# A transformer block on eight cores: five stages reordered by one step, and the weight casts begun later

## The chip, the cores and the metric

One Trainium2 chip, all eight cores. Each core has TensorE (PE), VectorE (DVE), ScalarE (ACT), GpSimd (POOL) and SyncE (SP, which here only issues transfers). Each engine works through its own instructions in order; semaphores tie the engines together. The metric is the device time in microseconds of the slowest core. Two cores share one of four batch items: each computes the output of one half of the tokens (one of them with the token order reversed), and reads the other half for the state of the backward scan.

## The reference

A block with adaptive norms over 4096 latent and 256 context tokens of width 1024. Two token mixers run side by side: gated linear attention (GLA) over row order and an mLSTM over column order, each forward and backward over the tokens. Their outputs are gated and projected; then comes a SwiGLU feed-forward.

```python
u = _modulate(_rms_norm(x, norm1_g[i]), sh1, sc1)              # norm of all tokens
# GLA, each direction: S_t = diag(a_t) S_{t-1} + k_t^T v_t, o_t = q_t S_t
b = jnp.cumsum(gc, axis=2)                                     # gc = log_sigmoid(z) / 16
q_dec = qc * jnp.exp(b)
scores = jnp.einsum('bhld,bhmd->bhlm', q_dec, kc * jnp.exp(-b))
o = scores @ vc + q_dec @ s
s_new = exp(b_last) * s + (kc * jnp.exp(b_last - b))^T @ vc
# mLSTM, each direction: C_t = f_t C_{t-1} + i_t v_t k_t^T, h_t = C_t q_t / max(|n_t . q_t|, 1)
qk = silu(conv3(concat(q, k)))                                 # before the mLSTM scan
y_gla = head_rms_norm(o) * silu(g);  y_m = head_rms_norm(h) * sigmoid(og)
y = gate_gla * (y_gla @ w_br_gla) + gate_m * (y_m @ w_br_mlstm)
x = x + g1 * (y @ w_out);  x = x + g2 * swiglu(norm2(x))
```

## The kernel before, in words

The program is one list of stages. In each, small functions named after what they do and the engine they issue to (`n_act`, `scan_dve`, `kf_pe`) are called by a loop in program order, and this order is the order of each engine's queue. `done(name, key)` raises a semaphore at the end of an instruction, `when(name, key)` is what another engine waits for. PSUM banks are handed out by a `Ring`, whose `take` makes TensorE wait for the reader of the bank's last contents. A barrier of all engines (`fence`) ends each stage.

1. Modulation (0 to 107 us). The shift and scale rows.
2. First GLA pass (107 to 409). Tiles of 128 tokens, n = 0 to 15 of the other half and 16, 17 of the context. The norm of a tile (`norm(n)`) is: SP loads 512 KB into one of two buffers `xs`; ScalarE squares and sums (L312), then Ln and Exp for the inverse root (L314, L316); VectorE scales (L321); GpSimd adds the shift and writes bf16 (L329); SP issues the transpose into `uTo`, two stores to `u_cols` and the load of tile n+2. A group is four tiles (512 tokens). For each, `lr_pe` (L358) makes the small projections, and for each of four heads `z_pe`, `k_pe`, then `out_act` (Exp L407, Ln L411, and the decay's Exp L449 once the scan is there), `out_dve` (scan L464, carry L466), and the product of key and decay `key_dve` (L479). One norm of the next group is called between `out_dve` and `key_dve` of each head. At the end, from 362.7, one block of large products (L498, L506) gives the backward state and the context's state.
3. Own-half GLA pass (409 to 724). The same with tiles 18 to 33: norms of four tiles, then per group `lr_pe`, per head `qk_pe` (L591, 16 matmuls), two scans (L624, L626), four exponentials (L608, L609), the exp and ln of the next head, the backward state of the last group (`back`: L678, L688, L700), four products (L635 to L642), and one norm of the next group; after the four heads the value products of the group's four tiles in one block (L655).
4. GLA forward part (724 to 948). 16 tiles: gate (L805, L813, L817), scores (L785, L793, L796), output products (L837 to L839), state (L849, L862, L827), and the output's norm (`y_act` L872, L874; `y_dve` L880, L886) and store. All PSUM banks are one ring. `fw_tokens` issues 12 transposes for a strip of 512 tokens after every fourth tile. `fw_load` brings value tile and backward state of tile t+2.
5. mLSTM gates and backward pass (948 to 1360). 8 groups of two chunks and the context: values (L1201) scaled for both directions (ScalarE L1216, VectorE L1231), key convolution (L1135, L1178 on), state (L1262, L1280), and in each step two rows of the adaLN weights, loaded by `late_sp` (L1306) and added up by `late_dve` (L1313).
6. mLSTM forward part (1360 to 1716). 16 chunks: output gate (`ogate_pe` L1467, tanh L1484, two GpSimd steps L1488, L1490), query convolution (L1414, L1438), scores (L1451, L1460), outputs (`out_pe`), `ratio_dve` (L1532 to L1538), state, `h_act` (L1569, L1573, L1575), `h_dve` (L1580), and the output product `y_dve` (L1585, L1591).
7. Merge and feed-forward (1716 to 2524). L1694, L1727, L1845, L1849, L1868.

The weights of stage 7 are cast from float32 to bf16 in DRAM by 38 transfers that GpSimd issues: `cast_pool(1)` takes the next of a list of 8 branch weights and 2 output weights (1024 KB written each), 22 feed-forward inputs (512 KB) and 6 feed-forward outputs (five of 1024 KB, one of 512 KB). Before, one is issued for each group of stage 2, each head of stage 3, each tile of stage 4 and, as far as any is left, each step of stages 5 and 6.

## Time and profile before

| | us |
|---|---|
| three runs | 2522.3, 2608.1, 2646.2; median 2608.1 |
| profiled execution, time | 2525.1 |
| its span, slowest core | 2524.0 |
| first GLA pass to its last head / its large products | 107 to 362 / 362 to 409 |
| own-half GLA pass | 409 to 724 |
| GLA forward part | 724 to 948 |
| mLSTM gates, backward pass | 948 to 1360 |
| mLSTM forward part | 1360 to 1716 |
| merge / feed-forward | 1716 to 2030 / 2030 to 2524 |

The spans of the eight cores lie between 2474.9 and 2524.0 us. Over the whole span TensorE is busy 64%, VectorE 37%, ScalarE 30%, GpSimd 18%. The profile of one execution is read by stage: the windows give the busy time of each engine in a stretch, the granted clock of TensorE as a share of full speed and the mean busy share of the 16 transfer engines. The timeline gives single instructions in order of time, with the idle time of the engine before each in brackets and what ended it. The chain of waits follows the execution back from its last instruction. SPq, POOLq and the like are the queues that issue.

### The profile page before, as it was taken

The page shows a single profiled execution, that of the slowest core. Times are in us where ns is not written, and L with a number is a line of the kernel's source. Part 1 is how long each engine was busy: PE and PEld are TensorE (multiplying, and loading weights), DVE is VectorE, ACT ScalarE, POOL GpSimd, SP SyncE. Part 2 cuts the span into 40 slices and gives each one's busy share as a digit, 9 for nine tenths or more (in the row PEclk, how much of TensorE's full clock was granted, in tenths as well). Part 3 has the DMA queues.
Part 4 walks back from the last instruction along what each step waited for, and adds up shares of the span by engine and source line. Part 5 has one row for each costly group of instructions (what it writes and reads, how often), then busy time and mean ns, then how long its engine had stood idle before and what let it go on. Part 6 is the DMA issues. An engine that isn't in the chain of part 4 may idle for free.

```text
span 2524.0 us, 26391 instructions; the slowest of 8 cores (2474.9 to 2524.0 us)
## 1 busy us (share of the span) xinstructions
PE 1623.3 (64%) x8031; PEld 780.6 (31%) x8031; DVE 944.2 (37%) x1715; ACT 767.3 (30%) x1528; POOL 455.8 (18%) x312
## 2 busy tenths in 40 slices
PE   4322344646845522756665666647999649999998
PEld 0101122212323311323232444423444324444443
DVE  0233331557533322555553544541333502322223
ACT  0132331545524421423231444441233201211121
...
GB/s 213 63 131 128 93 67 66 113 130 145 135 152 125 130 124 147 122 164 149 163 160 148 94 109 102 102 59 280 112 123 140 184 196 17 67 34 51 37 31 51
DMA packets 323010, 293.79 MB, mean 116 GB/s; under 512 B 254642, under 2 KB 256082, under 8 KB 318486
## 3 DMA queue, kind: packets, MB, share of 16 engines
...
## 4 chain that ended last, share of the span: by engine, by line
PE 47%; DMA 13%; DVE 13%; ACT 9%; issue 8%; SPq 6%; POOL 1%; another core or an unknown queue 1%; DVEq 0%; ACTq 0%; POOLq 0%
PE ps L1694 9%; PE ps L1845 6%; PE ps L1868 6%; PE ps L1849 6%; PE ps L1201 3%; PE ps L1727 2%; DMA sb_sgl<-s_gla 2%; DMA sb_uTo<-sb_utm 2%; DMA sb_waL<-w_ada 2%; PE ps L1508 2%; DVE sb_tp L464 2%; SPq L770 1%; PE ps L498 1%; DMA sb_wa<-w_ada 1%; ACT sb_njk L312 1%
## 5 line engine op out<-in xcount | busy, mean ns | idle before, releaser
L1694 PE MATMUL ps<-sb_Y,sb_X 128*128 128x512 bf16 x1024 | 226.9, 383 | 34.8 <-DMA sb_Y<-u_cols 32.2
L1845 PE MATMUL ps<-sb_u2T,sb_X 128*128 128x512 bf16 x704 | 167.7, 381 | 53.3 <-DMA sb_u2T<-u_scr 53.3
L1849 PE MATMUL ps<-sb_u2T,sb_X 128*128 128x512 bf16 x704 | 166.3, 379 | 0.0
L1859 DVE TENSOR_TENSOR sb_hT<-sb_Y,ps 128x512 bf16<-128x512 f32 x88 | 60.5, 687 | 263.8 <-PE ps L1849 224.8
L1868 PE MATMUL ps<-sb_Y,sb_hT 128*128 128x512 bf16 x704 | 152.6, 379 | 4.6 <-DVE sb_hT L1859 4.6
L1694 PEld LDWEIGHTS ps<-sb_Y,sb_X 128*128 128x128 bf16 x1024 | 101.0, 99 | 158.6 <-issue 40.4
L1201 PE MATMUL ps<-sb_wkv,sb_uTg 128*128 128x512 bf16 x544 | 134.5, 411 | 0.0
L1854 ACT ACTIVATE sb_Y<-ps 128x512 f32<-128x512 f32 x88 | 52.2, 597 | 229.3 <-PE ps L1845 229.3
L358 PE MATMUL ps<-sb_uTo,sb_wlr 128*112 128x512 bf16 (+1 forms) x40 | 16.4, 591 | 161.5 <-DMA sb_uTo<-sb_utm 161.5
L1845 PEld LDWEIGHTS ps<-sb_u2T,sb_X 128*128 128x128 bf16 x704 | 69.2, 98 | 137.5 <-issue 55.4
L1216 ACT ACTIVATE sb_vtf<-ps,sb_wk 128x256 bf16<-128x256 f32 x128 | 53.0, 470 | 181.3 <-PE ps L1201 181.3
L1262 PE MATMUL ps<-sb_vtb,sb_kT 128*128 128x256 bf16 x136 | 28.0, 324 | 112.4 <-DVE sb_vtb L1231 100.6
L1868 PEld LDWEIGHTS ps<-sb_Y,sb_hT 128*128 128x128 bf16 x704 | 68.6, 98 | 88.6 <-issue 6.5
L1849 PEld LDWEIGHTS ps<-sb_u2T,sb_X 128*128 128x128 bf16 x704 | 68.9, 98 | 83.2 <-issue 0.3
L329 POOL TENSOR_TENSOR sb_utm<-sb_xs,sb_SH 128x1024 bf16<-128x1024 f32 x18 | 42.1, 2338 | 275.9 <-DVE sb_xs L321 275.9
L1414 PE MATMUL ps<-sb_uTg,sb_wqo 128*128 128x272 bf16 x256 | 53.9, 383 | 54.0 <-ACT sb_th L1484 35.2
L329 POOL TENSOR_TENSOR sb_ub<-sb_xs,sb_SH 128x1024 bf16<-128x1024 f32 x16 | 43.2, 2697 | 247.9 <-DVE sb_xs L321 247.9
L1135 PE MATMUL ps<-sb_uTg,sb_wkv 128*128 128x512 bf16 (+1 forms) x288 | 63.3, 382 | 32.4 <-DMA sb_wkv<-w_mlstm 32.4
L837 PE MATMUL ps<-sb_SH,sb_Pg 128*128 128x256 bf16 x64 | 22.1, 345 | 92.8 <-DMA sb_sgl<-s_gla 77.0
L321 DVE SCALAR_TENSOR_TENSOR sb_xs<-sb_xs,sb_nsm,sb_MS 128x1024 f32<-128x1024 f32 x34 | 49.2, 1448 | 80.7 <-ACT sb_nsm L316 80.7
L655 PE MATMUL ps<-sb_wv,sb_uTi 128*128 128x512 bf16 x256 | 68.6, 436 | 15.8 <-DVE sb_QK L640 15.8
L1201 PEld LDWEIGHTS ps<-sb_wkv,sb_uTg 128*128 128x128 bf16 x544 | 55.9, 105 | 71.8 <-issue 19.3
...
## 6 DMA issues: line engine op xcount, KB each, us to landing
sb_xs<-x SPq DMA_DIRECT2D x32, 512.0 KB, 5.1
sb_waL<-w_ada SPq DMA_DIRECT2D x32, 512.0 KB, 5.6
w_ffn_in_b<-w_ffn_in POOLq DMA_DIRECT2D x22, 512.0 KB, 6.6
sb_X<-w_ffn_in_b SPq DMA_DIRECT2D x22, 512.0 KB, 6.1
w_branch_b<-w_branch POOLq DMA_DIRECT2D x8, 1024.0 KB, 9.5
...
```

The costliest lines, as they stand in the source:

```text
L329: pool.tensor_tensor(out=dst[n][0], in0=xs[n % 2][:], in1=SH[s][:], op=ALU.add).then_inc(*done("n_u", n))
L655: mm = pe.matmul(pb[:, :], lhsT=uTo[gi % 2][:, kc, j * 128:(j + 1) * 128], rhs=wv[:, kc, half * 512:(half + 1) * 512], start=(kc == 0), st ...
L1135: mm = pe.matmul(pb[:, 0:N], lhsT=wkv[:, kc, ci * 128:(ci + 1) * 128], rhs=uTg[b][:, kc, 31:31 + N], start=(kc == 0), stop=(kc == 7))
L1201: mm = pe.matmul(pb[:, :], lhsT=uTg[x_ % 2][:, kc, c0:c0 + 128], rhs=wkv[:, kc, 512 + half * 512:1024 + half * 512], start=(kc == 0), stop ...
L1216: a_ = act.activation(out=vtf[n_ % 3][:, h * 256:(h + 1) * 256], in_=pb[:, (h % 2) * 256:(h % 2) * 256 + 256], func=AF.Copy, scale=weight( ...
L1414: mm = pe.matmul(pb[:, 0:272], lhsT=wqo[:, kc, ci * 128:(ci + 1) * 128], rhs=uwin(b)[:, kc, :, 0:34], start=(kc == 0), stop=(kc == 7))
L1694: mm = pe.matmul(pb[:, :], lhsT=wbr[j][:, w, kc, :], rhs=rhs[:, kc, :], start=(kc == 0), stop=(kc == 7))
L1845: mm = pe.matmul(pa[:, :], lhsT=wfi[fc][:, kc, 0, :], rhs=u2T[s % 2][:, kc, :], start=(kc == 0), stop=(kc == 7))
L1849: mm = pe.matmul(pb[:, :], lhsT=wfi[fc][:, kc, 1, :], rhs=u2T[s % 2][:, kc, :], start=(kc == 0), stop=(kc == 7))
L1854: act.activation(out=sa_[n_ % 2], in_=pa[:, :], func=AF.Silu).then_inc(*done("f_sa", (s, fc)))
L1859: dve.tensor_tensor(out=hT[:, fc, :], in0=sa_[n_ % 2], in1=pb[:, :], op=ALU.mult).then_inc(*done("f_h", (s, fc)))
L1868: mm = pe.matmul(pb[:, :], lhsT=hT[:, fc, (t % 4) * 128:(t % 4) * 128 + 128], rhs=wfo[:, fc, half * 512:(half + 1) * 512], start=(fc == 0) ...
```

## The change

Stage 2: the input buffer of the norms' squares and the buffers of own-half tiles live through stages 2 to 4. The shift is added by VectorE instead of GpSimd. `norm(k)` advances k steps; a step is ScalarE's part of tile n and VectorE's and SP's parts of tile n-1. `out_act` is cut in two: Exp and Ln, and later `decay_act`. The loop issues Exp, Ln and scan of the next head ahead of decay and product of this one; it norms two tiles a head for the first four heads, then one, up to tile 21. There are three transposed group buffers in place of two.

Stage 3: the same order; the values of one tile are computed with each head. `z_head` and the scan of the next group's first head stand at the end of a group. Stage 4: the output product and store of tile t-1 follow the state update of tile t; the outputs have four banks of their own; three transposes of the next strip are issued with each tile. Stage 5: for half of each tile ScalarE does the second value scaling too; the adaLN rows are loaded one step ahead. Stage 6: one VectorE instruction in `y_dve` replaces the two GpSimd steps, and `y_dve` of chunk i-1 stands before `out_pe` and `ratio_dve` of chunk i. No cast is issued in stages 2 and 3: 16 are issued in stage 4 (10 of 1024 KB), 17 in stage 5 and 5 in stage 6.

```diff
-        def n_pool(n):
-            s = 1 if order[n] < 0 else 0
-            pool.wait_ge(*when("n_x", n))
+            dve.wait_ge(*when("n_x", n))
             if n > 2:
-                pool.wait_ge(*when("ld_uT%d" % (n % 3), n - 3))
-                pool.wait_ge(*when("st_u%d" % (n % 3), n - 3))
-            pool.tensor_tensor(out=dst[n][0], in0=xs[n % 2][:], in1=SH[s][:], op=ALU.add).then_inc(*done("n_u", n))
+                dve.wait_ge(*when("ld_uT%d" % (n % 3), n - 3))
+                dve.wait_ge(*when("st_u%d" % (n % 3), n - 3))
+            dve.tensor_tensor(out=dst[n][0], in0=xs[n % 2][:], in1=SH[s][:], op=ALU.add).then_inc(*done("n_u", n))
...
+        def norm(k):
+            for _ in range(k):
+                n = normed[0]
+                if n < 34:
+                    n_act(n)
+                if 0 < n < 35:
+                    n_dve(n - 1), n_sp(n - 1)
+                    if n + 1 < 34:
+                        n_sp_load(n + 1)
+                normed[0] += 1
...
-            for gi in range(5):
-                lr_pe(gi, u), lr_act(gi), lr_dve(gi), lr_sp(gi)
-                cast_pool(1)
...
-                    out_act(gi, h, d), out_dve(gi, h, d)
-                    if x_ < nn:
-                        norm(n_next + x_)
-                    key_dve(gi, h, d), key_sp(gi, h, d)
+            z_unit(0), out_act(*units[0]), out_dve(*units[0])
+            for x_, (gi, h, d) in enumerate(units):
+                if x_ + 1 < len(units):
+                    z_unit(x_ + 1)
+                if d == 1:
+                    k_pe(gi, h)
+                if x_ + 1 < len(units):
+                    out_act(*units[x_ + 1]), out_dve(*units[x_ + 1])
+                decay_act(gi, h, d), key_dve(gi, h, d), key_sp(gi, h, d)
+                norm(2 if x_ < 4 else 1 if normed[0] < 22 else 0)
...
+            z_head(5, 0), scan_dve(5, 0)
+            for x_, (gi, h) in enumerate(heads):
+                if x_ + 1 < len(heads) and h < 3:
+                    z_head(gi, h + 1)
+                qk_pe(gi, h)
+                exp_act(gi, h, 0), exp_act(gi, h, 1)
+                if x_ + 1 < len(heads) and h < 3:
+                    scan_dve(gi, h + 1)
+                if gi > 5:
+                    back(gi - 1, 3 - h)
+                mul_dve(gi, h), kb_sp(gi, h)
+                v_pe(gi, 3 - h), v_act(gi, 3 - h), v_sp(gi, 3 - h)
+                norm(1)
+                if h == 3 and gi < 8:
+                    z_head(gi + 1, 0), scan_dve(gi + 1, 0)
...
-            ring = Ring(ps, pe, when)
+            ring = Ring(ps[4:8], pe, when)
+            oring = Ring(ps[0:4], pe, when)
...
-                y_act(t), y_dve(t), y_sp(t)
+                if t > 0:
+                    y_dve(t - 1), y_sp(t - 1)
+                y_act(t)
                 if t + 2 < 16:
                     fw_load(t + 2)
-                if t % 4 == 3 and t // 4 + 2 < 4:
-                    fw_tokens(t // 4 + 2)
+                if t // 4 + 1 < 4:
+                    fw_tokens(t // 4 + 1, [t % 4])
                 cast_pool(1)
...
+                            if half == 1:
+                                for h in (2, 3):
+                                    a_ = act.activation(out=vtb[n_ % 4][:, h * 256:(h + 1) * 256], ..., func=AF.Copy, scale=weight(wk, wx, 1, h, ck, j))
...
+                    if i == 0:
+                        late_sp(0), late_sp(1)
                     for _ in range(2):
-                        if n_late < 32:
-                            late_sp(n_late), late_dve(n_late)
+                        if i > 0 and n_late < 32:
+                            late_dve(n_late)
                             n_late += 1
+                    for n_ in (n_late, n_late + 1):
+                        if i > 0 and n_ < 32:
+                            late_sp(n_)
                     cast_pool(1)
...
                 def y_dve(i):
+                    dve.wait_ge(*when("m_th", (i, 1)))
+                    dve.scalar_tensor_tensor(out=th[i % 2][:], in0=th[i % 2][:], scalar=1.0, in1=mnorm[:], op0=ALU.add, op1=ALU.mult).then_inc(*done("m_gg", i))
...
-                    ogate_pe(i), ogate_act(i), ogate_pool(i)
+                    ogate_pe(i), ogate_act(i)
...
+                    if i > 0:
+                        y_dve(i - 1), y_sp(i - 1)
                     out_pe(i), ratio_dve(i)
...
-                    h_act(i), h_dve(i), y_dve(i), y_sp(i)
+                    h_act(i), h_dve(i)
```

VectorE's queue in the first GLA pass, end of one group and start of the next, before (`sb_tp` is the scan, `sb_kt` the key product, `sb_xs` the norm's scaling, `sb_lrs` the projection's split):

```order
L464 SCALAR_TENSOR_TENSOR sb_tp<-sb_ts,sb_carry,sb_zz 128x512
L466 TENSOR_TENSOR sb_carry<-sb_tp,sb_ts 128x1
L321 SCALAR_TENSOR_TENSOR sb_xs<-sb_xs,sb_nsm,sb_MS 128x1024
L479 TENSOR_TENSOR sb_kt<-ps,sb_tE 128x512
L381 TENSOR_TENSOR sb_lrs<-ps,sb_lrs 32x512
L464 SCALAR_TENSOR_TENSOR sb_tp<-sb_ts,sb_carry,sb_zz 128x512
```

The same place now:

```order
L494 TENSOR_TENSOR sb_kt<-ps,sb_tE 128x512
L328 SCALAR_TENSOR_TENSOR sb_xs<-sb_xs,sb_nsm,sb_MS 128x1024
L333 TENSOR_TENSOR sb_utm<-sb_xs,sb_SH 128x1024
L328 SCALAR_TENSOR_TENSOR sb_xs<-sb_xs,sb_nsm,sb_MS 128x1024
L333 TENSOR_TENSOR sb_utm<-sb_xs,sb_SH 128x1024
L392 TENSOR_TENSOR sb_lrs<-ps,sb_lrs 32x512
L479 SCALAR_TENSOR_TENSOR sb_tp<-sb_ts,sb_carry,sb_zz 128x512
L481 TENSOR_TENSOR sb_carry<-sb_tp,sb_ts 128x1
L494 TENSOR_TENSOR sb_kt<-ps,sb_tE 128x512
```

The addition of the shift (into `sb_utm`) stands behind each scaling, two tiles come between heads, and the scan of the next group's first head comes ahead of the product of this group's last.

VectorE's queue at the end of the first own-half group, before (`sb_QK` are the four products, `sb_totb` the scan's totals, `sb_R` the state):

```order
L642 TENSOR_TENSOR sb_QK<-ps,sb_tE 128x512
L321 SCALAR_TENSOR_TENSOR sb_xs<-sb_xs,sb_nsm,sb_MS 128x1024
L381 TENSOR_TENSOR sb_lrs<-ps,sb_lrs 32x512
L624 SCALAR_TENSOR_TENSOR sb_tp<-sb_rsm,sb_ts 128x512
L626 SCALAR_TENSOR_TENSOR sb_tp<-sb_ts,sb_rsm 128x512
L628 TENSOR_TENSOR sb_totb<-sb_tp,sb_ts 128x4
L700 SCALAR_TENSOR_TENSOR sb_R<-sb_R,sb_dec,ps 128x256 x4
```

The same place now:

```order
L656 TENSOR_TENSOR sb_QK<-ps,sb_tE 128x512
L328 SCALAR_TENSOR_TENSOR sb_xs<-sb_xs,sb_nsm,sb_MS 128x1024
L333 TENSOR_TENSOR sb_ub<-sb_xs,sb_SH 128x1024
L392 TENSOR_TENSOR sb_lrs<-ps,sb_lrs 32x512
L638 SCALAR_TENSOR_TENSOR sb_tp<-sb_rsm,sb_ts 128x512
L640 SCALAR_TENSOR_TENSOR sb_tp<-sb_ts,sb_rsm 128x512
L642 TENSOR_TENSOR sb_totb<-sb_tp,sb_ts 128x4
L638 SCALAR_TENSOR_TENSOR sb_tp<-sb_rsm,sb_ts 128x512
```

The norm that feeds the next group's projection stands right before it, and that head's scans follow at once.

VectorE's queue in the mLSTM forward part, an odd chunk up to its ratio, before (`sb_qa` the query convolution, `sb_Pm` the masked scores, `sb_rr` the ratio):

```order
L1438 SCALAR_TENSOR_TENSOR sb_qa<-ps,sb_vpp,sb_qa 128x256
L1440 SCALAR_TENSOR_TENSOR sb_qa<-ps,sb_vpp,sb_qa 128x256
L1438 SCALAR_TENSOR_TENSOR sb_qa<-ps,sb_vpp,sb_qa 128x256
L1440 SCALAR_TENSOR_TENSOR sb_qa<-ps,sb_vpp,sb_qa 128x256
L1460 TENSOR_TENSOR sb_Pm<-ps,sb_mk 128x512 x4
L1532 COPY sb_rr<-ps 128x8
```

The same place now (`sb_th` the gate, `sb_myb` the output of the chunk before):

```order
L1480 SCALAR_TENSOR_TENSOR sb_qa<-ps,sb_vpp,sb_qa 128x256
L1482 SCALAR_TENSOR_TENSOR sb_qa<-ps,sb_vpp,sb_qa 128x256
L1480 SCALAR_TENSOR_TENSOR sb_qa<-ps,sb_vpp,sb_qa 128x256
L1482 SCALAR_TENSOR_TENSOR sb_qa<-ps,sb_vpp,sb_qa 128x256
L1502 TENSOR_TENSOR sb_Pm<-ps,sb_mk 128x512 x4
L1621 SCALAR_TENSOR_TENSOR sb_th<-sb_th,sb_mnorm 128x1024
L1623 RECIPROCAL sb_ssq<-sb_ssq 128x4
L1629 SCALAR_TENSOR_TENSOR sb_myb<-sb_hf,sb_ssq,sb_th 128x256 x4
L1568 COPY sb_rr<-ps 128x8
```

Three rows, the output of the chunk before, stand between the masked scores and the ratio; they followed the state's update of their own chunk before.

## Rows read from the trace of the kernel before

**Rows 1.** Windows: stretch, length; busy PE, PEld, DVE, ACT, POOL; clock, DMA share, GB/s.

```profile
149.00:199.00 50.00, 14.36 (x44) 5.73 (x44) 19.32 (x17) 16.85 (x32) 9.83 (x5) 0.60 0.52 118
409.00:446.00 37.00, 0.00 (x0) 0.00 (x0) 9.18 (x6) 6.47 (x16) 9.82 (x5) 0.52 0.66 124
523.00:585.00 62.00, 43.39 (x159) 18.14 (x160) 42.46 (x49) 33.55 (x67) 23.53 (x12) 0.80 0.62 139
724.00:948.00 224.00, 112.77 (x628) 65.01 (x628) 75.61 (x186) 93.58 (x208) 78.84 (x57) 0.74 0.66 129
1096.00:1319.00 223.00, 143.59 (x720) 67.76 (x718) 122.37 (x273) 76.81 (x162) 22.61 (x22) 0.82 0.54 155
1380.00:1716.00 336.00, 198.50 (x1609) 130.47 (x1606) 160.77 (x418) 144.85 (x327) 120.73 (x77) 0.77 0.40 96
```

**Rows 2.** Timeline of the first norms: start, duration, engine, line, what.

```profile
121.21 1.33 SPq L337 DMA_TRANSPOSE sb_uTo<-sb_utm  x1
...
123.89 0.50 SPq L307 DMA_DIRECT2D sb_xs<-x  x1
...
128.56 1.06 ACT L312 ACTIVATE sb_njk<-sb_xs 128x1024 bf16<-128x1024 f32 x1 [9.59 <-DMA sb_xs<-x]
```

**Rows 3.** Timeline of two heads of the first GLA pass.

```profile
207.89 1.28 DVE L464 TENSOR_TENSOR_SCAN sb_tp<-sb_ts,sb_carry,sb_zz 128x512 f32<-128x512 f32 x1 [2.48 <-ACT sb_ts L411]
...
209.86 1.04 ACT L312 ACTIVATE sb_njk<-sb_xs 128x1024 bf16<-128x1024 f32 x1
...
211.77 1.28 DVE L321 SCALAR_TENSOR_TENSOR sb_xs<-sb_xs,sb_nsm,sb_MS 128x1024 f32<-128x1024 f32 x1 [2.34 <-ACT sb_nsm L316]
212.35 0.72 ACT L411 ACTIVATE sb_ts<-sb_te,sb_cvals 128x512 f32<-128x512 f32 x1
213.09 0.69 DVE L479 TENSOR_TENSOR sb_kt<-ps,sb_tE 128x512 bf16<-128x512 f32 x1
213.34 2.34 POOL L329 TENSOR_TENSOR sb_utm<-sb_xs,sb_SH 128x1024 bf16<-128x1024 f32 x1 [24.00 <-DVE sb_xs L321]
213.70 3.06 DVE L464 TENSOR_TENSOR_SCAN sb_tp<-sb_ts,sb_carry,sb_zz 128x512 f32<-128x512 f32 x1
```

**Rows 4.** Chain of waits, first and second GLA pass: start, duration, what.

```profile
138.01 11.36 DMA sb_uTo<-sb_utm
...
199.17 3.60 PE ps L358 x8
...
362.66 3.59 PE ps L498 x8
...
446.57 3.65 PE ps L358 x8
```

**Rows 5.** Timeline of the own-half GLA pass: slowed scan, value products.

```profile
555.47 3.31 DVE L626 TENSOR_TENSOR_SCAN sb_tp<-sb_ts,sb_rsm 128x512 f32<-128x512 f32 x1
...
564.25 8.75 PE L655 MATMUL ps<-sb_wv,sb_uTi 128*128 128x512 bf16 x32 [1.20 <-DVE sb_QK L640]
```

**Rows 6.** Transfers by line: KB each, median us from issue to landing.

```profile
w_ffn_in_b<-w_ffn_in POOLq DMA_DIRECT2D x22, 512.0 KB, 6.6
...
w_branch_b<-w_branch POOLq DMA_DIRECT2D x8, 1024.0 KB, 9.5
...
w_ffn_out_b<-w_ffn_out POOLq DMA_DIRECT2D x5, 1024.0 KB, 14.1
```

**Rows 7.** Waits of the GLA forward part: us in total, times, longest.

```profile
PE ps L837 <- DMA sb_sgl<-s_gla: 77.0, 7, 19.1
```

**Rows 8.** Timeline of VectorE, mLSTM backward pass; idle time before in brackets.

```profile
1161.23 2.67 DVE L1313 SCALAR_TENSOR_TENSOR sb_SH<-sb_waL,sb_scs,sb_SH 128x1024 f32<-128x1024 f32 x2 [12.84 <-DMA sb_waL<-w_ada]
```

**Rows 9.** Timeline of VectorE, two chunks of the mLSTM forward part.

```profile
1513.38 0.17 DVE L1532 COPY sb_rr<-ps 128x8 f32<-128x8 f32 x1 [1.12 <-PE ps L1511]
...
1522.90 1.67 DVE L1591 SCALAR_TENSOR_TENSOR sb_myb<-sb_hf,sb_ssq,sb_th 128x256 bf16<-128x256 f32 x4 [0.24 <-DVE sb_ssq L1585]
...
1535.33 0.17 DVE L1532 COPY sb_rr<-ps 128x8 f32<-128x8 f32 x1 [2.85 <-PE ps L1511]
```

142 lines of the change are left out of this document (66 added, 76 removed).

## The prediction

> **What bounds the kernel now.** I read the time by stage first [rows 1]. From 1716 us on (merge and feed-forward) no line of the program changes, so whatever happens must happen in the 1609 us between 107 and 1716, and there every stage waits. In the first GLA pass (the other half's tokens, 50 us a group) TensorE is busy 14 us of 50 and VectorE 19; the own-half GLA pass takes 62 us a group with TensorE at 43 and VectorE at 42; the GLA forward part 224 us with TensorE at 113 and the transfer engines at 0.66; the mLSTM backward pass 223 us for 5.4 groups (41 us each) with TensorE at 144; the mLSTM forward part 336 us (21 us for each of 16 chunks) with TensorE at 199. Chains of waits bound these stages, not an engine.
>
> The timeline shows the chains. In the first pass one head is a string: ScalarE exp and ln, VectorE scan, ScalarE decay, then the norm of a later tile (ScalarE, VectorE, GpSimd), then the next scan, which takes 3.06 us where GpSimd's 2.34 us addition runs beside it, against 1.28 us alone [rows 3]. The last tile's transpose (11.4 us, with a cast just issued) and the small projection follow in the open [rows 4]. In the own half the same: a scan of 3.31 us, and 8.75 us of value products as one block at the group's end [rows 5].
>
> **The change, part by part**, against the profiled execution (2524.0 us span, 2525.1 us in all). That is near the fastest run shown, 2522.3; the median of the three is 2608.1, 3.3% above, and the highest 4.9%.
>
> *First GLA pass (107 to 362).* The next head's exp, ln and scan now come ahead of this head's product; the addition moves to VectorE; tiles are normed in two halves one step apart and ahead of need, and four tiles of the own half too. VectorE's work per head and tile is 1.28 + 0.69 + 1.28 and the addition. No row shows that on VectorE: 0.69 us (a product of half its elements) and 2.34 us (GpSimd's) are its ends, and I take line 321's 1.28, the same shape [rows 3]. That is 4.5 us, 4.7 with the carry. But a tile still has only two input buffers. From the end of its addition a tile's store and transpose are issued and then the next load, 2.7 us, and 4.7 us after its issue ScalarE starts [rows 2]; then the norm's ScalarE steps with exp and ln 3.2, scan and carry 1.6, product 0.7, scaling and addition 2.7 [rows 3]: 15.6 us for two tiles, 7.8 each. The first scan: 158 now (149.4 and 8.7 from the projection on), 149 then, as the transfer of 11.4 us loses the cast, worth about 7, and two additions 1.1 each [rows 3, 4]. Four steps with two tiles each, 63; nine with one, 70; three group heads with 3.3 us of ScalarE each, 10; three full heads at 4 us, eight half ones at 2, one group head, 33. End at 325 minus what the last group head hides, I say 320, against 362.7 [rows 4]: **-42**. Ends: -60 if VectorE's sum is the limit, -20 if loads land in 7 us.
>
> *Own-half GLA pass (409 to 724).* Today the projection starts at 446.6, 37 us after the barrier, with TensorE idle [rows 1, 4]. Then one tile is left: scaling and addition 2.7, transpose 4 (an estimate: the 11.4 had a cast and a full queue ahead), and 8.7 from projection to scan [rows 3, 4]. First scan 15 us after the barrier, not 45: -30. Then 16 heads: VectorE has 10.6 us a head now (42.5 / 4), loses 2.0 of the slowed scan and gains 1.3: 9.9; ScalarE 8.4; TensorE 10.8 [rows 1, 5]. I take 10.0 in the first group, 10.6 in two, 9 in the last, and 14.5 us in the open at each of three group ends: transpose 4, projection to scan 7.5, the scan 3. The value products that covered these are spread over the heads. 40 + 85 + 36 + 44 = 205 against some 236 now from first scan to last value product: -31, and -1 for stores without casts. Sum **-62**; ends -85 (group ends covered) and -30 (only the start).
>
> *GLA forward part (724 to 948).* The output product comes one step late with four PSUM banks of its own, and the 12 transposes of a strip are issued three at a time. The load for tile t+2 no longer waits for the output of tile t, only for that of t-1. Against it, the first 16 casts are now here: 10 of 1024 KB and 6 of 512 KB instead of 5 and 11, 2.5 MB more. At 9.5 us per MB [rows 6] that is 24 us of transfer on 148 (0.66 x 224) [rows 1], so 172. Ends: 172 us if they never rest, -52; 172/0.66 = 260, the share of now, +36. Of 77 us of waits for loads [rows 7] I count some 35 to two strips' issue, which go, and 37 to five large casts, which become ten. I take **-25**, nearer to the lower end, as steps without such a wait take 9 us and each load gets most of two steps to land.
>
> Here the Trainium skill speaks against the change. "DMA: Bandwidth & Descriptors", section "SWDGE vs HWDGE vs iDMA", says that inside a transfer engine the queues of the two kinds of issue are served in turn. By that rule alone each large cast takes its turns from every load and ten of them double the 37 us: this term would be +2, not -25. The 77 us of waits agree with the rule's direction, not with its size.
>
> *mLSTM backward pass (998 to 1360).* Rows of the adaLN weights are requested just ahead of their use, behind a group's transposes on SP's queue; VectorE idles 12.8 us once a group for them [rows 8]. Now they are requested a step ahead. Half of the second value scaling moves to ScalarE, which has 77 us of work in 223. Added: one cast a step, two of 512 KB a group. Transfers per group: 0.54 x 41 = 22, and 2 x 3.3 to 2 x 6.6 [rows 1, 6]: 29 to 35; TensorE 26.4. So 29 to 41 us a group; I take 33.5, 8 x -7.5 = -60, and +3 for a pair of row updates that now follows the last step: **-57**, ends -90 and -10.
>
> *mLSTM forward part (1380 to 1716).* GpSimd's two steps on the gate become one VectorE step of 1.28, and the output product of chunk i-1 stands right ahead of chunk i's ratio. ScalarE's order, which carries the chain (squares, tanh, the freed bank), is the same. VectorE has 1.28 + 0.4 + 1.67 = 3.4 us more before the ratio; in odd chunks it was idle 2.85 us there, in even ones 1.12 [rows 3, 9]: +2.3 and +0.6, eight pairs, **+22**. Ends 0 and +30. The last five casts have 21 us each to pass.
>
> Sum: 2525 - 42 - 62 - 25 - 57 + 22 = 2361; I say **2362 us**.
>
> **The rivals.**
> *Engines, not buffers, are the limit* (A): first pass -60, own half -85, forward -25, backward pass -85, mLSTM forward +10: 2280. For it: no engine is above 0.7 in these stages [rows 1]. Against: the 4.7 us from a load's issue to its use, with two buffers [rows 2].
> *Transfers give back half* (B): first pass -30, own half -50, forward +10, backward -21 (38 us a group), mLSTM forward +25: 2525 - 66 = 2459. For it: the 77 us of waits for loads [rows 7]. Against: small casts sit beside 9 us steps with no such wait.
> *Each cast stands on top of a step* (C, slower): a load behind a cast is late, and every queue holds its order. All 38 casts now lie after 724: 15 of 1024 KB at 9.5 to 14.1 and more, 23 of 512 KB at 6.6 [rows 6], some 334 us. With the gains free of casts (-42, -62, forward part -62 at steps of 9 us, backward -101 at groups of 28 us, +22 = -245) this gives 2614, slower by 3.5%. It decides from three quarters of a cast's landing time exposed. Against it: in the forward part now at most half of the large casts' time is exposed, and none of the small ones'.
>
> **Chances.** Forecast (2300 to 2420) 0.58; A 0.12; B 0.22, of it 0.04 above 2472; C 0.02; small gain or none for reasons not seen 0.06. The range holds the forecast and B, and with them the spread of runs of one kernel: **2295 to 2465**. Within 2% (about what a measurement of this kernel can tell from no change) begins at 2472 against the fast run: faster 0.90, same 0.07, slower 0.03.
>
> **What would show it.** First pass: a norm every 7.8 us, no scan of 3 us, the large products of its end at about 320. Own half: first scan 15 us after the barrier, three gaps of 10 us or more at group ends. Forward part: transfer share above 0.8, waits for the state's load near large casts. Backward pass: no VectorE wait above 5 us for the weights' rows, groups of 33 us. mLSTM forward: 22 us a chunk, VectorE no longer idle before the ratio. I am wrong if loads take over 10 us to land in the first pass, if TensorE is granted a lower clock in these stages than now, or if a wait holds SP's queue behind VectorE.

## The result, and the profile after

The changed kernel takes 2447.7 us in the median of four runs (2436.9 to 2618.7). It stands to the kernel before as **0.970** (95% interval 0.963 to 0.977): 3.0% faster. Runs in which one die had a lower clock are left out of every ratio here, which leaves `e6_strips_in_two_tiles` one run and no ratio. The profiled execution took 2444.0 us, with a span of 2442.8 on its slowest core. Forecast were 2362 us and 6.4%. The time lies inside the range (2295 to 2465), which was drawn wide enough to hold the rival B too, but the gain is less than half of what was forecast.

A stage is measured here from one event to the next, the same in each kernel: start of the last large product of the first GLA pass, first gate product of the GLA forward part, first small product of the mLSTM gates, first product of the query convolution, first branch product, first feed-forward product, end. For the slowest core of each execution, and as the median of the eight cores:

| stage | before | changed | difference | forecast | medians |
|---|---|---|---|---|---|
| start to the end of the first GLA pass | 408.4 | 363.5 | -44.9 | -42 | 407.7, 357.9 |
| own-half GLA pass | 320.0 | 258.5 | -61.5 | -62 | 305.8, 259.8 |
| GLA forward part | 230.4 | 264.2 | **+33.8** | **-25** | 220.9, 255.4 |
| mLSTM gates and backward pass | 409.2 | 365.3 | -43.9 | -57 | 410.7, 366.2 |
| mLSTM forward part | 348.7 | 379.5 | +30.8 | +22 | 348.9, 377.9 |
| merge | 336.4 | 340.5 | +4.1 | 0 | 337.8, 340.0 |
| feed-forward | 470.9 | 471.3 | +0.4 | 0 | 471.6, 471.6 |
| sum | 2524.0 | 2442.8 | -81.2 | -164 | |

Of the 83 us that are missing, 59 are in the GLA forward part, 13 in the backward pass, 9 in the mLSTM forward part.

The windows of the changed kernel, with the columns of [rows 1] (stretch, length; busy PE, PEld, DVE, ACT, POOL; clock, DMA share, GB/s):

```profile
107.00:317.00 210.00, 62.97 (x225) 27.58 (x226) 98.64 (x123) 88.92 (x181) 0.00 (x0) 0.61 0.52 124
...
364.00:622.00 258.00, 160.61 (x648) 69.68 (x649) 143.70 (x218) 128.32 (x256) 31.45 (x17) 0.78 0.42 109
622.00:886.00 264.00, 107.74 (x628) 61.27 (x628) 80.87 (x199) 93.12 (x208) 82.39 (x63) 0.71 0.82 124
...
926.00:1251.00 325.00, 237.66 (x1168) 111.17 (x1168) 173.31 (x354) 136.54 (x309) 48.05 (x48) 0.84 0.88 195
1251.00:1410.00 159.00, 89.26 (x684) 57.61 (x684) 72.70 (x176) 59.24 (x134) 25.11 (x27) 0.77 0.92 132
```

The transfer share is the column that moved. In the GLA forward part it is 0.82 where it was 0.66 [rows 1], for less throughput (124 GB/s, 129 before). Split by queue, from the first gate product to the first mLSTM gate product (231 us before, 264 us changed; packets, MB, share of the 16 engines), the transfers that SP issues are these, before and then changed:

```profile
q1 hardware_dynamic: 26816, 17.85, 30.5%
...
q1 hardware_dynamic: 26789, 17.79, 41.1%
```

The same 18 MB of loads, stores and transposes fill the engines for 108 us where they filled them for 70, so each of these transfers stays in the engines longer. In the backward pass the share is 0.88 where it was 0.54. The profile's page says the same in its chain of work that ended last, where SP's queue, which only issues transfers, has 6% of the span before and 12% now (before, changed, and the landing of the large casts now):

```profile
PE 47%; DMA 13%; DVE 13%; ACT 9%; issue 8%; SPq 6%; POOL 1%; another core or an unknown queue 1%; DVEq 0%; ACTq 0%; POOLq 0%
...
PE 41%; DMA 16%; DVE 13%; SPq 12%; issue 7%; ACT 7%; another core or an unknown queue 1%; POOL 1%; DVEq 0%; ACTq 0%; POOLq 0%
...
w_branch_b<-w_branch POOLq DMA_DIRECT2D x8, 1024.0 KB, 19.8
```

The last row is the median from issue to landing of the eight branch casts; the same line took 9.5 us before [rows 6], in the GLA passes, and the five large casts of the GLA forward part took 14.1.

The waits of TensorE in the GLA forward part, total, times and longest, changed kernel:

```profile
PE ps L856 <- DMA sb_sgl<-s_gla: 71.3, 6, 31.1
PE ps L824 <- DMA sb_uTi<-u_cols: 70.8, 4, 20.5
```

The first answers to [rows 7] and has hardly fallen (77.0). The second is the wait for a strip's transposes ahead of its first gate product. The same view of the kernel before has it once, at the start of the part:

```profile
PE ps L805 <- DMA sb_uTc<-u_cols: 18.8, 1, 18.8
```

So the change took 6 us of waits out of this part and put 52 us of new ones in.

### The profile page after: what moved, and what is told of

The parts are those of the page before. It is cut to its first block, busy times and chain, and to the rows that moved or that the text cites. A ratio compares the mean times of both kernels' runs of the same rounds, so it can differ in the third digit from the quotient of the medians.

```text
span 2442.8 us, 26439 instructions; the slowest of 8 cores (2413.5 to 2442.8 us)
## 1 busy us (share of the span) xinstructions
PE 1618.8 (66%) x8031; PEld 775.7 (32%) x8031; DVE 928.7 (38%) x1697; ACT 786.7 (32%) x1596; POOL 298.2 (12%) x246
## 4 chain that ended last, share of the span: by engine, by line
PE 41%; DMA 16%; DVE 13%; SPq 12%; issue 7%; ACT 7%; another core or an unknown queue 1%; POOL 1%; DVEq 0%; ACTq 0%; POOLq 0%
PE ps L1735 9%; PE ps L1886 6%; PE ps L1909 6%; PE ps L1890 6%; DMA sb_sgl<-s_gla 3%; SPq L1126 2%; DMA sb_uTg<-u_cols 2%; DMA sb_xs<-x 2%; SPq L789 2%; DMA sb_waL<-w_ada 2%; PE ps L1768 2%; PE ps L513 2%; DMA sb_wa<-w_ada 1%; DVE sb_xs L328 1%; PE ps L240 1%
## 5 line engine op out<-in xcount | busy, mean ns | idle before, releaser
L1886 PE MATMUL ps<-sb_u2T,sb_X 128*128 128x512 bf16 x704 | 168.0, 382 | 53.8 <-DMA sb_u2T<-u_scr 53.8
L1226 PE MATMUL ps<-sb_wkv,sb_uTg 128*128 128x512 bf16 x544 | 128.6, 397 | 0.0
L824 PE MATMUL ps<-sb_wqk,sb_uTi 128*128 128x512 bf16 x256 | 65.4, 414 | 70.8 <-DMA sb_uTi<-u_cols 70.8
L1160 PE MATMUL ps<-sb_uTg,sb_wkv 128*128 128x512 bf16 (+1 forms) x288 | 75.5, 428 | 52.0 <-DMA sb_wkv<-w_mlstm 32.4
L702 POOL TENSOR_TENSOR sb_Sbg<-sb_R,sb_dec 128x1024 bf16<-128x1024 f32 x16 | 30.4, 1901 | 566.5 <-ACT sb_dec L628 411.1
L1456 PE MATMUL ps<-sb_uTg,sb_wqo 128*128 128x272 bf16 x256 | 52.6, 376 | 65.0 <-DMA sb_uTg<-u_cols 33.8
L605 PE MATMUL ps<-sb_uTi,sb_wqk 128*128 128x512 bf16 x256 | 70.7, 439 | 12.5 <-DVE sb_QK L654 12.5
L408 PE MATMUL ps<-sb_lrs,sb_wup 98*128 98x512 bf16 (+1 forms) x56 | 22.1, 475 | 83.2 <-DVE sb_lrs L392 83.2
L319 ACT ACTIVATE sb_njk<-sb_xs 128x1024 bf16<-128x1024 f32 x34 | 35.8, 1053 | 125.4 <-DMA sb_xs<-x 109.8
L856 PE MATMUL ps<-sb_SH,sb_tE 128*128 128x256 bf16 x64 | 20.0, 312 | 75.0 <-DMA sb_sgl<-s_gla 71.3
L240 PE MATMUL ps<-sb_wa,sb_scs 128*2 128x512 f32 x64 | 37.0, 745 | 48.8 <-DMA sb_wa<-w_ada 48.8
## 6 DMA issues: line engine op xcount, KB each, us to landing
w_branch_b<-w_branch POOLq DMA_DIRECT2D x8, 1024.0 KB, 19.8
```

Of the source, the lines that this page charges most:

```text
L240: mm = pe.matmul(ps[q][0:2, :], lhsT=scs[:, kc, :], rhs=wa[kc][:, q * 512:(q + 1) * 512], start=(kc == 0), stop=(kc == 7))
L605: mm = pe.matmul(pb[:, :], lhsT=wqk[:, kc, w * 512 + h * 128:w * 512 + (h + 1) * 128], rhs=uTo[gi % 2][:, kc, :], start=(kc == 0), stop=(k ...
L824: mm = pe.matmul(pb[:, :], lhsT=uTc[s % 2][:, kc, j * 128:(j + 1) * 128], rhs=wg[:, kc, half * 512:(half + 1) * 512], start=(kc == 0), sto ...
L1160: mm = pe.matmul(pb[:, 0:N], lhsT=wkv[:, kc, ci * 128:(ci + 1) * 128], rhs=uTg[b][:, kc, 31:31 + N], start=(kc == 0), stop=(kc == 7))
L1226: mm = pe.matmul(pb[:, :], lhsT=uTg[x_ % 2][:, kc, c0:c0 + 128], rhs=wkv[:, kc, 512 + half * 512:1024 + half * 512], start=(kc == 0), stop ...
L1456: mm = pe.matmul(pb[:, 0:272], lhsT=wqo[:, kc, ci * 128:(ci + 1) * 128], rhs=uwin(b)[:, kc, :, 0:34], start=(kc == 0), stop=(kc == 7))
```

## The experiments

Twelve more kernels were timed against the kernel before. They answer four questions. All stage lengths below are medians over the eight cores.

### Order and casts, apart

`e1_casts_at_end`, on the changed kernel (and `e9_before_casts_at_end`, the same on the kernel before):

```diff
-                cast_pool(1)
-                    cast_pool(1)
-                    cast_pool(1)
...
                 cast_pool(99)
```

> The changed kernel with one thing altered: none of the 38 weight casts is issued before the end of the mLSTM forward part; there all 38 stand in one block ahead of the merge. The stages from the first GLA pass to the mLSTM forward part so run without a cast. Stage lengths by the same events as in the result (changed kernel: GLA forward part 264 us, mLSTM gates and backward pass 365, mLSTM forward part 380; before: 230, 409, 349). Theory T (traffic): the casts lengthen the other transfers that are under way, and that is the whole loss. Then GLA forward 165 to 185, mLSTM backward 300 to 335, mLSTM forward 355 to 370, the two GLA passes as now (45 and 258 us from their starts, within 3). Rival O (order): the step that now comes one late in the GLA forward part, the transposes issued three at a time, and the output product ahead of the ratio are the loss. Then GLA forward 240 to 264, mLSTM forward 375 to 380. The whole time says little here: the block of casts at the end lies in the open, by both theories some 150 to 250 us.

> The kernel before with no cast ahead of the end of the mLSTM forward part and all 38 in one block there: what the old order takes by stage without casts. With it, both orders stand with and without casts (the changed order without: 363, 262, 171, 331; with the casts of before: 396, 311, 236, 328). Theory P (product): the reordering pays only where no cast runs beside it, since its chains then end in loads. Then the old order gains less from the casts' going: first GLA pass 370 to 385, own half 285 to 300, GLA forward 175 to 200, mLSTM backward 405 to 412, mLSTM forward 349. Rival Q (sum): reordering and casts add up, and the old order gains as much as the new one does: first pass 365 to 378, own half 255 to 275, GLA forward 160 to 175.

`e2_before_late`, on the kernel before:

```diff
             for gi in range(5):
                 lr_pe(gi, u), lr_act(gi), lr_dve(gi), lr_sp(gi)
-                cast_pool(1)
...
-                    cast_pool(1)
                     mul_dve(gi, h), kb_sp(gi, h)
```

> The kernel before with one thing altered: no cast in the two GLA passes, so that the first of the 38 casts comes in the GLA forward part, as in the changed kernel. The order of all else is the old one. T: GLA forward part 260 to 285 us (230 before), mLSTM backward 425 to 460 (409), mLSTM forward 365 to 385 (349), and the two GLA passes together 10 to 50 us shorter; in all 10 to 80 us slower than before. O: GLA forward 230 to 240, mLSTM backward 409 to 420, mLSTM forward 349 to 355; in all 0 to 40 us faster than before.

`e3_casts_as_before`, on the changed kernel (the added waits hold each cast behind the norm that GpSimd's queue had ahead of it before):

```diff
                 if (h, d) == (0, 1):
                     lr_all(gi)
+                    pool.wait_ge(*when("n_u", min(33, normed[0] - 2)))
+                    cast_pool(1)
...
+                pool.wait_ge(*when("n_u", min(33, normed[0] - 2)))
+                cast_pool(1)
                 mul_dve(gi, h), kb_sp(gi, h)
```

> The changed kernel with the casts where the kernel before has them: one in each of the 5 groups of the first GLA pass, one in each of the 16 heads of the own-half pass, one in each of the 16 tiles of the GLA forward part, the last one after that. T: GLA forward 185 to 210 us, mLSTM backward 300 to 335, mLSTM forward 355 to 370, and the two GLA passes 15 to 60 us longer than in the changed kernel, since their norms wait for loads and transposes: 2310 to 2400 in all. O: GLA forward 250 to 264, mLSTM forward 375 to 380, the GLA passes 15 to 60 us longer: 2430 to 2480.

Measured, us:

| order | casts | first pass | own half | GLA fwd | mLSTM bwd | mLSTM fwd | ratio to before |
|---|---|---|---|---|---|---|---|
| old | as before | 407.7 | 305.8 | 220.9 | 410.7 | 348.9 | 1 |
| old | from GLA fwd on (e2) | 373.1 | 287.8 | 239.6 | 435.2 | 349.6 | 0.996 (0.993 to 0.999) |
| old | none till the end (e9) | 370.7 | 288.7 | 170.0 | 405.8 | block | 1.052 (1.043 to 1.060) |
| new | as before (e3) | 380.6 | 316.1 | 227.9 | 329.4 | 361.7 | 0.971 (0.968 to 0.974) |
| new | from GLA fwd on (changed) | 357.9 | 259.8 | 255.4 | 366.2 | 377.9 | 0.970 (0.963 to 0.977) |
| new | none till the end (e1) | 358.1 | 260.5 | 171.0 | 328.5 | block | 1.007 (1.004 to 1.009) |

This table is the answer to most of the question:

- The later start of the casts is worth **next to nothing in all**. With the new order, 23 and 56 us saved in the two GLA passes come back as 28, 37 and 16 in the next three stages (e3 against the changed kernel: ratios 0.971 and 0.970). The old order says nearly so too: 0.996.
- Without casts the order is worth 13 us (first pass), 28 (own half), -1 (GLA forward) and 77 (backward pass). In the own-half pass it is worth nothing (10 us lost) while casts run beside it: norms and transposes one step ahead are transfers, and in e3's own half a norm's load takes 8.8 us and a transpose 8.0, against 4.2 and 3.1 in the changed kernel. Theory P (the reordering pays only where no cast runs) fits that pass alone. In the first pass the order pays more beside casts (27 us, 407.7 against 380.6) than without them (13), and in the backward pass it pays 81 us with next to no casts (e3) and 69 beside 17 of them (against e2). In the GLA forward part the old order gained as much from the casts' going as rival Q said (170.0).
- In the GLA forward part the casts are the main cost: 171 us without them, 255 with the sixteen of the change. Theory T of e1 is borne out there to within its bounds (165 to 185) and in the backward pass (300 to 335).
- Neither theory was right everywhere. For e2, T said 260 to 285 us in the GLA forward part and 365 to 385 in the mLSTM forward part; they took 240 and 350, inside O's ranges, and so did the whole. T was right there in the backward pass alone (435). In e3 the GLA forward part took 228 us, between T's range and O's, the last two stages took what T said, and the GLA passes lost more (79 us) than T allowed; so the whole, 2452 us, fell into O's range.

The block of 38 casts at the end costs 233 us in either order (594.8 - 361.7 and 582.5 - 348.9), 6.1 us each. Spread over the stages before the merge they cost 137 us in the changed kernel (against e1, with 16 in the mLSTM forward part) and 136 in e3. In the old order, against e9, they cost 110 us where the kernel before has them and 101 in e2. So the new order pays more for the same casts than the old one, and part of what it gains goes there.

### The strips of the GLA forward part

`e5_strips_as_before` and `e6_strips_in_two_tiles`, on the changed kernel:

```diff
-            fw_load(0), fw_tokens(0), fw_load(1)
+            fw_load(0), fw_tokens(0), fw_load(1), fw_tokens(1)
...
-                if t // 4 + 1 < 4:
-                    fw_tokens(t // 4 + 1, [t % 4])
+                if t % 4 == 3 and t // 4 + 2 < 4:
+                    fw_tokens(t // 4 + 2)
```

```diff
-                if t // 4 + 1 < 4:
-                    fw_tokens(t // 4 + 1, [t % 4])
+                if t // 4 + 1 < 4 and t % 4 < 2:
+                    fw_tokens(t // 4 + 1, [2 * (t % 4), 2 * (t % 4) + 1])
```

> The changed kernel with one thing altered in the GLA forward part: the 12 transposes of a strip of 512 tokens are issued as one block again, at the end of every fourth tile and two strips ahead (a strip is complete four tiles before its use), instead of three with each tile of the strip before. Theory L (late strips): in the changed kernel the last three transposes of a strip are issued in the tile just ahead of the strip's first gate product, and TensorE waits 71 us in 4 places for them, 53 more than before; this is a wait that the change adds. Then these waits fall to some 19 us and the part takes 210 to 235 us against 264. Rival M: the transfers are the limit here, with ten casts of 1024 KB, and what is not waited for the strips is waited for the state's loads (71 us in 6 places now). Then the part takes 250 to 270 us.

> The changed kernel with the 12 transposes of the next strip issued six at a time in the first two tiles of a strip, so that two tiles lie between the last of them and their use; all else as changed. L: waits for the strips 19 to 35 us, the part 205 to 230 us against 264. M: 250 to 270 us.

Measured: e5 235.4 us (222 to 248 over the cores) and e6 223.3 (208 to 249), against 255.4 (245 to 265). The whole of e5 stands at 0.960 (0.956 to 0.964), and e6's span is 2428 us. In both the wait for strips went as L said, but the length of e5 lies at the upper end of L's range (235), and that of its slowest core (246) between L and M. The waits of TensorE on core 2 of e5:

```profile
PE ps L856 <- DMA sb_sgl<-s_gla: 97.7, 9, 28.1
...
PE ps L824 <- DMA sb_uTi<-u_cols: 17.6, 1, 17.6
```

The strips' wait fell from 71 to 18 us, but the state's loads took 26 us of that back: while the casts are there, M holds for half of it. Without casts L is clean: e1 and e7 (below) differ in this part only by the strips, and take 171.0 and 146.5 us. The late strips cost 24.5 us by themselves, about what the rest of the reordering gains there (170.0 in the old order without casts).

`e10_small_casts_first`, on the changed kernel:

```diff
-        casts = [(wbr_b[i], wbr_d[i]) for i in range(8)]
+        casts = [(wfi_b[i], wfi_d[i]) for i in range(22)]
+        casts += [(wbr_b[i], wbr_d[i]) for i in range(8)]
         casts += [(wo_b[:, i * 4096:(i + 1) * 4096], wo_d[:, i * 4096:(i + 1) * 4096]) for i in range(2)]
-        casts += [(wfi_b[i], wfi_d[i]) for i in range(22)]
```

> The changed kernel with the list of casts begun by the 22 of 512 KB: the 16 of the GLA forward part are then all small (8 MB written instead of 13), and the mLSTM backward pass gets 6 small and 11 of 1024 KB instead of 15 small, one or two large. Theory B (bytes): a stage loses in proportion to the bytes cast in it. GLA forward: 171 without casts, about 252 with 13 MB, so 215 to 228 here; mLSTM backward: 329 without, 367 with 8.5 to 9 MB, so 380 to 395 here; the whole within 25 us of the changed kernel. Rival N (number): it is the count of transfers that costs: GLA forward 240 to 262, mLSTM backward 360 to 370.

Measured: GLA forward 206.7 us, mLSTM backward 404.0, the whole 0.968 (0.957 to 0.979). With the same count of casts, fewer bytes take 49 us off the one part and more bytes put 38 on the other. N is out and B holds in kind, with both lengths outside its ranges (215 to 228 and 380 to 395) on the side of a steeper slope: 5 MB move from one part to the other, at 8 to 10 us each. TensorE's waits for the state's load are nearly gone, those for the late strips are not:

```profile
PE ps L824 <- DMA sb_uTi<-u_cols: 57.2, 3, 22.6
...
PE ps L856 <- DMA sb_sgl<-s_gla: 9.2, 4, 4.1
```

### The backward pass

`e8_late_rows_as_before`, on the changed kernel:

```diff
-                    if i == 0:
-                        late_sp(0), late_sp(1)
                     for _ in range(2):
-                        if i > 0 and n_late < 32:
-                            late_dve(n_late)
+                        if n_late < 32:
+                            late_sp(n_late), late_dve(n_late)
                             n_late += 1
-                    for n_ in (n_late, n_late + 1):
-                        if i > 0 and n_ < 32:
-                            late_sp(n_)
```

> The changed kernel with the rows of the adaLN weights requested right ahead of their use again in the mLSTM backward pass, as the kernel before does; the split of the value scaling and the casts stay. The prediction's step for this pass rests on these rows: 12.8 us of VectorE's idle time a group, 7.5 us a group gained. If that step is right, the pass takes 395 to 430 us against 365. If the gain came from the value scaling on two engines (TensorE waited 101 us for it before), it stays at 360 to 380 us. Half and half gives 380 to 395.

Measured: 425.4 us against 366.2, the whole 0.995 (0.992 to 0.998). One request moved ahead by one step carries most of the gain of this pass: the old order with the same casts (e2) takes 435.2, so 59 of 69 us go with the rows, and 10 are left for the value scaling and the rest. The waits of e8 in this pass, TensorE's and then VectorE's:

```profile
PE ps L1298 <- DVE sb_vtb L1264: 115.9, 9, 17.3
...
DVE sb_G L1349 <- DMA sb_waL<-w_ada: 38.1, 9, 15.8
```

VectorE waits for the rows again, up to 15.8 us. And TensorE waits 116 us for the value scaling although half of the second scaling is on ScalarE. It waited 101 us before and 38 in the changed kernel (19.6 and 18.0 at two lines), so the wait that the rival pointed to came and went with the rows: it is the same wait one engine further on.

### The mLSTM forward part

`e4_y_at_end` and `e12_casts_in_odd_chunks`, on the changed kernel:

```diff
-                    if i > 0:
-                        y_dve(i - 1), y_sp(i - 1)
                     out_pe(i), ratio_dve(i)
...
-                    h_act(i), h_dve(i)
+                    h_act(i), h_dve(i), y_dve(i), y_sp(i)
```

```diff
                         load_sp(i + 2)
-                    cast_pool(1)
+                    if i % 2 == 1:
+                        cast_pool(1)
```

> The changed kernel with the output product of an mLSTM chunk back at the end of its own chunk, behind the state's update, instead of ahead of the next chunk's ratio; the gate still takes its one VectorE step, in front of the product. The prediction's step (3.4 us of VectorE work ahead of the ratio, +22 us) says mLSTM forward part 350 to 362 us against 380. T in its strict form (only the five casts in this part cost) says 372 to 380. If both hold, the chunks behind the casts get shorter by 1 to 2 us each and those beside them do not: 362 to 372.

> The changed kernel with the last five casts issued after every odd chunk of the mLSTM forward part instead of after each of the first five. What is asked: why the output product ahead of the ratio costs this part 13 us without casts in it and 30 with five (median of the cores: 349, 362, 378), while with the product at the chunk's end the same five cost nothing. Theory K (collision): with the store of the chunk's output no longer ahead of them, SP issues a group's transposes some 10 us earlier in the chunk, and in the profiled core within 2 us of a cast (1279.9 and 1281.5), where they take 39 us to land instead of 8 to 9; an odd chunk's cast is issued some 20 us after one group's transposes and 20 us ahead of the next one's. Then 360 to 368 us. Rival V (volume): 4.5 MB more in these 380 us are the cost, wherever they lie: 373 to 380 us.

Measured: e4 348.2 us (the whole 0.958, 0.954 to 0.962), below all three ranges given for it, and e12 361.3 (0.963, 0.956 to 0.971), in K's range, against 377.9. With the output product at the chunk's end five casts cost nothing; with it ahead of the ratio they cost 16 us beside each group's transposes and nothing 20 us away from them (361.7 without casts in e3). So the 29 us are **13 of order and 16 of a collision**, and V is out. The timeline shows the collision. The changed kernel (start, duration, issuing queue, line; for PE the idle time before in brackets):

```profile
1279.93 14.51 SPq L1126 DMA_TRANSPOSE sb_uTg<-u_cols  x1
...
1281.46 0.57 POOL L188 DMA_DIRECT2D w_ffn_out_b<-w_ffn_out  x1
...
1318.90 3.79 PE L1456 MATMUL ps<-sb_uTg,sb_wqo 128*128 128x272 bf16 x16 [8.80 <-DMA sb_uTg<-u_cols]
```

and e4:

```profile
1290.65 0.57 POOL L188 DMA_DIRECT2D w_ffn_out_b<-w_ffn_out  x1
...
1302.14 6.34 SPq L1126 DMA_TRANSPOSE sb_uTg<-u_cols  x1
```

In e4 SP's queue first waits for the chunk's output (its store stands ahead of the next group's transposes), so they come 11.5 us after the cast. In the changed kernel this store comes later, SP's queue is free, and transposes and cast start 1.5 us apart. The medians from issue to landing in the part's first 150 to 160 us, changed kernel and then e4:

```profile
w_ffn_out_b<-w_ffn_out POOLq DMA_DIRECT2D x4, 1024.0 KB, 28.2
...
sb_uTg<-u_cols SPq DMA_TRANSPOSE x8, 21.5
```

```profile
w_ffn_out_b<-w_ffn_out POOLq DMA_DIRECT2D x4, 1024.0 KB, 9.6
...
sb_uTg<-u_cols SPq DMA_TRANSPOSE x8, 5.9
```

Both take three to four times as long to land. A wait that was removed is what made them meet. It is so on all eight cores: in the changed kernel each issues the first cast 1.5 to 1.6 us after a group's transposes, and these take 22 to 38 us to land, against 8 to 9 in e12. Behind its first product, the part waits for transposes on five cores (15 to 28 us, and takes 377 to 389); on the other three it does not (0.2 us at most, 361 to 363). So the 16 us are those of the typical core, and three of eight pay nothing.

### A version that beats both

`e7_casts_moved` and `e11_casts_moved_2`: the changed kernel with e4's order and e6's strips, and with the casts where transfers have room. The semaphore of the casts is split in four, so that the merge waits only for the weights that it loads next. The core of e11 (e7 has 4 casts ahead of `g_pe(0)`, 8 in the mLSTM forward part, and 6 in place of 10):

```diff
                             a_blk_pe(s, j), a_blk_act(s, j), a_blk_dve(s, j), a_blk_pool(s, j)
+                            if s * 8 + j >= 10:
+                                cast_pool(1)
...
-                sp.wait_ge(*when("pl_cast", len(casts) - 1))
+                sp.wait_ge(*when("pl_cast0", 11))
...
+                    if f_ in (2, 18):
+                        sp.wait_ge(*when("pl_cast%d" % (1 if f_ == 2 else 2), 27 if f_ == 2 else 31))
...
+                sp.wait_ge(*when("pl_cast3", 37))
                 for q_ in range(2):
                     sp.dma_start(out=Y[:, q_ * 11264:(q_ + 1) * 11264], in_=wfo_b[:, q_ * 11264:(q_ + 1) * 11264]).then_inc(*done("ld_wfo", q_, 16))
```

> A version that should beat both kernels, from what the first four runs showed: the changed kernel with (1) the output product of an mLSTM chunk at the end of its chunk, (2) the strips' transposes in the first two tiles of a strip, (3) the 38 casts where the transfers have room: 4 of 1024 KB beside the large products that end the first GLA pass, 8 in the mLSTM forward part (one in every second chunk), 26 in the merge, the feed-forward's weights by then ahead of their loads; none in the GLA passes, the GLA forward part and the mLSTM backward pass. If the losses are those of the casts and of the two late steps, by stage: 363, 260, 140 to 165, 328 to 333, 349 to 355, 340 to 370, 471: 2260 to 2310. If the merge, which is TensorE-bound, can't hold 26 casts, it takes 380 to 450 us and the whole 2310 to 2390.

> The version of e7 with the casts placed once more: none beside the large products of the first GLA pass (4 there made the pass 30 us longer), 16 in the mLSTM forward part (one a chunk), 22 in the merge. By stage: 358 to 363, 260, 143 to 150, 323 to 330, 348 to 360 (no wait for loads in this part with five casts), 370 to 395, 471: 2280 to 2325. If the mLSTM forward part can't hold 16 casts, ten of them large, it takes 370 to 400 and the whole 2310 to 2350.

Measured: e7 2346.1 us, 0.927 (0.924 to 0.931); e11 **2307.1 us, 0.915 (0.910 to 0.921)**, 8.5% faster than the kernel before, and 5.7% faster than the changed kernel by the two ratios (0.915 / 0.970). By stage e11 takes 358.5, 260.4, 146.4, 326.7, 348.9, 378.6, 472.1. The 38 casts cost 39 us there, all in the merge (340 without), in place of 137. e7 missed twice. Its merge took 388.4 us, in the range given for a merge that can't hold 26 casts. And its first pass took 394.4 us, not 363, for a reason like that of the mLSTM forward part. TensorE's longest wait at the large products of e7:

```profile
PE ps L515 <- DMA sb_kkf<-sb_kt: 41.5, 1, 41.5
```

In the changed kernel this wait is 6.3 us. Four large casts, issued at 308.5 just ahead of the last key transposes, hold these up by 35 us. The large products themselves need no transfer, but that gave no room to casts that start before the last transposes. What bounds e11 now stands in its page: TensorE is busy 69% of the span (66% in the changed kernel), and its longest wait from the merge on is the one for the feed-forward's first strip (53.8 us in the changed kernel):

```profile
PE ps L1887 <- DMA sb_u2T<-u_scr: 74.6, 1, 74.6
```

## Why the prediction went wrong where it did

**First GLA pass (-42, measured -44.9).** Right by its own steps. The first scan starts at 149.2 us (forecast 149), the large products at 317.0 (forecast 320), and two norms follow every 15.3 us away from the group starts, as the two-buffer limit of 7.8 us a tile says. The timeline of the changed kernel (ScalarE's squares with the idle time before; then the first large product and the own half's first projection and scan):

```profile
149.20 1.22 DVE L479 TENSOR_TENSOR_SCAN sb_tp<-sb_ts,sb_zz 128x512 f32<-128x512 f32 x1 [2.34 <-ACT sb_ts L422]
...
179.53 1.06 ACT L319 ACTIVATE sb_njk<-sb_xs 128x1024 bf16<-128x1024 f32 x1 [9.76 <-DMA sb_xs<-x]
...
183.19 1.04 ACT L319 ACTIVATE sb_njk<-sb_xs 128x1024 bf16<-128x1024 f32 x1
...
194.82 1.06 ACT L319 ACTIVATE sb_njk<-sb_xs 128x1024 bf16<-128x1024 f32 x1 [9.82 <-DMA sb_xs<-x]
...
316.99 2.29 PE L513 MATMUL ps<-sb_kkf,sb_utm 128*128 128x512 bf16 x5 [6.25 <-DMA sb_kkf<-sb_kt]
...
371.75 3.63 PE L369 MATMUL ps<-sb_uTi,sb_wlr 128*112 128x512 bf16 x8 [8.01 <-DMA sb_uTi<-sb_ub]
...
380.38 1.23 DVE L638 TENSOR_TENSOR_SCAN sb_tp<-sb_rsm,sb_ts 128x512 f32<-128x512 f32 x1 [2.35 <-ACT sb_ts L422]
```

ScalarE idles 9.8 us ahead of each pair, always for the load: the buffers, not an engine, set the pace. What the prediction did not see is whose gain it was. It gave the absent casts 7 us; by e9 and e1 they give 37 us in the old order, and the order then 13; taken the other way round, by e3, the order gives 27 and the casts 23. That the sum came out as forecast is luck to this extent.

**Own-half pass (-62, measured -61.5).** The first scan is 16.5 us behind the barrier (363.9; forecast 15), every scan takes 1.23 us, no longer 3.31 [rows 5], and the group ends stay open: the first group's last scan starts at 407.8, the next group's first at 432.6, 14.6 us more than the 10.2 between two heads (forecast 14.5; 17 to 18 at the two later ends). That it agrees to a microsecond is luck of the core: by the cores' medians it is -46, since the profiled core of the kernel before had the longest own half of all (320 of 299 to 320). Again the casts' going is part of it (17 us in the old order, 56 in the new).

**GLA forward part (-25, measured +33.8).** This is the step that failed, and it failed in two terms.

The first is the sentence "Of 77 us of waits for loads [rows 7] I count some 35 to two strips' issue, which go, and 37 to five large casts, which become ten". The two waits at the strips' issue are there in the kernel before (19.1 and 17.8 us), but they are for the most part the casts' too. The old order with the same lumps of twelve transposes and no cast (e9) has this left of the 77:

```profile
PE ps L835 <- DMA sb_sgl<-s_gla: 14.8, 2, 8.1
```

So the casts cause some 62 of the 77 us, not 37, and removing the lump could give 15, not 35. With ten large casts in place of five the waits for these loads stayed at 71 us. The casts were priced by transfer time alone, with the value taken near the lower of the two ends (-52 and +36), which did hold the result. e10 measures the bytes: 48.7 us less for 5 MB less, as it happens the 9.5 us per MB that was taken; but it is lost in full, not hidden by steps of 9 us.

The second is a cost that was put at nothing. The prediction took the twelve transposes, three with each tile, as a smaller lump on SP's queue, and did not ask when the last of them must be there. A strip was complete four tiles ahead; now its last three transposes are issued in the very tile before its use, and their landing lies in the open three times: 52 us of new waits with casts, and 24.5 us of stage length without. The diff shows it (`t // 4 + 2` became `t // 4 + 1`). By the cores' medians the part takes 220.9 us before, 255.4 changed, and 223.3 with the strips in two tiles (e6): 32 us are the late strips', and even without them the part would not have gained. The clock is not the cause: it is 0.71 where it was 0.74, and yet TensorE is busy 108 us in this part, against 113 before.

The Trainium skill's rule ("DMA: Bandwidth & Descriptors", section "SWDGE vs HWDGE vs iDMA": an engine serves the queues of the two kinds of issue in turn) gave +2 for this term and so came nearer than the forecast; e6, without the late strips, stands at +2.4 by the medians. The traces agree with it in kind: the state's load lands in 9.7 us in the median where it took 5.3, the large casts in 19.8 and 10.2 where they took 14.1. They do not show both sides paying alike in engine time. In the mLSTM forward part, where a group's transposes meet a cast, both land three to four times later (21.5 against 5.9, 28.2 against 9.6), but the packets that SP issues fill 72% of the engines' time in the changed kernel and 43% in e4, for the same 16 MB in 159 and 149 us, while those of the casts fill 20% and 22%.

**mLSTM backward pass (-57, measured -43.9).** The mechanism and the price of a group are right: between a group's transposes lie 33.4 us (956.8 to 1157.4, six groups), 33.5 were forecast, 40.3 before (1030.1 to 1271.8). The term was mis-sized by its count. It took eight groups at -7.5 us; six have this period and give -41, and the stretches ahead of the first (31 us in both) and behind the last (96 and 94) gave 3. VectorE's waits for the rows reach 8.2 us, and forecast were none above 5: one step ahead was not always enough.

**mLSTM forward part (+22, measured +30.8).** The order was priced at +22 and measured 13 (e3 without casts here): of the 2.3 and 0.6 us per chunk some 0.8 each came. "The last five casts have 21 us each to pass" was wrong where it mattered: they had 21 us each, but began beside the transposes.

**The rivals.** B's total (2459) is 15 us from the profiled time, but by luck, as a sum of errors: it gave the two GLA passes too little (-80 for -106) and the GLA forward part +10 for +34. A is out for the changed kernel. Its number, 2280, comes near e11's 2307, but not stage by stage: it had -85 for the own half, where e11 gains 45 by the medians, and -25 for the GLA forward part, where e11 gains 75. C, each cast on top of a step, did not decide: the 137 us that 38 casts cost are 3.6 us a cast, under half of a landing.

**The small terms.** The addition of the shift takes 1.22 us on VectorE (1.28 taken, ends 0.69 and 2.34), the gate's step 1.21 (1.28 taken).
